# Products of zeros ahead of the transposes in the first block's attention

### What is the reference?

```python
def block(b, q0):
    t = q0 + jnp.arange(Q_BLOCK)
    ...
    s_c = jnp.einsum('qgrd,ngd->grqn', qn, k_cmp[b]) * scale
    p_c = masked_softmax(s_c, cmp_end[None, :] <= t[:, None])
    o_c = jnp.einsum('grqn,ngd->qgrd', p_c.astype(v_cmp.dtype), v_cmp[b])
    ...
    s_s = jnp.einsum('qgrd,gqkd->grqk', qr, ks) * scale
    p_s = masked_softmax(s_s, m_s[:, None])
    o_s = jnp.einsum('grqk,gqkd->qgrd', p_s.astype(vs.dtype), vs)
    ...
    o = g[..., 0:1] * o_c + g[..., 1:2] * o_s + g[..., 2:3] * o_w
    return o.reshape(Q_BLOCK, B_WIDTH)
```

### What does the change do?

In every round from 1 to the last that has scores, TensorE gets four products between the scores of group i and the transposes of group i - 1. Their weights are 128 x 128 zeros, and their moving operand is the same 128 columns of zeros taken four times, 512 columns, both as two-byte numbers over the constant that the kernel has. They write the score bank of group i - 1 that VectorE has just read, ahead of the scores of group i + 1 that overwrite it; for this they wait on `shifted`. No result depends on them.

```diff
+IDLE_PRODUCTS = 4
+
+
 def attention(prog, groups, mem):
...
+            def keep_busy(i):
+
+
+                pe.wait_ge(shifted, shifts[i])
+                for _ in range(IDLE_PRODUCTS):
+                    pe.matmul(psum[:, 2 * ((i + 1) % 2), :], zeros, spread(zeros.unsqueeze(1), 4, P), start=True, stop=True)
+
+            zeros = prog.const("zero").bitcast(BF16)[:, 0:P]
             for i in range(total + 2):
                 if i < total:
                     score(i, groups[i])
+                if 1 <= i < total:
+                    keep_busy(i)
                 if 1 <= i <= total:
                     turn(i - 1, groups[i - 1])
                 if i >= 2:
```

### Where does the old version spend its time?

One profiled execution on the slowest core, in us unless ns is written; L12 is line 12 of the kernel. 1 busy time (PEld: TensorE's weight loads), 2 busy tenths in 40 slices (PEclk: granted clock), 3 DMA queues, 4 the chain that ended last, 5 costly groups with the idle time before them and its releaser, 6 DMA issues. The chain is left out here.

```text
span 3805.9 us, 47912 instructions
## 1 busy us (share of the span) xinstructions
PE 3686.9 (97%) x20582; PEld 2739.2 (72%) x20582; DVE 713.6 (19%) x1588; ACT 521.8 (14%) x1277; POOL 168.8 (4%) x155
## 2 busy tenths in 40 slices
PE   8998999999899999999999989999999999999999
PEld 6756677776567676765775767568888888888886
DVE  1012300101410136332002462420110101101001
ACT  1012300100310133230102322210000000000000
POOL 0000000000000003010011030110000000000000
PEclk9997799999999999699999998999999999999999
DMA  6421044343234331133334111448778777787773
GB/s 273 166 107 78 33 166 164 135 161 134 83 138 158 122 125 55 46 138 157 150 125 160 67 56 51 185 192 297 275 276 297 273 294 281 273 296 276 285 289 146
DMA packets 57355, 664.52 MB, mean 175 GB/s; under 512 B 7904, under 2 KB 8544, under 8 KB 11520
## 3 DMA queue, kind: packets, MB, share of 16 engines
q1 hardware_dynamic: 52704, 651.25, 44.9%
q10 hardware_dynamic: 4512, 11.24, 0.8%
HBM read 661.42 MB, written 1.05 MB: 174 GB/s over the span
## 5 line engine op out<-in xcount | busy, mean ns | idle before, releaser
L3558 PEld LDWEIGHTS psum<-arena,ring 128*128 128x128 f32 x7168 | 834.7, 191 | 104.0 <-issue 102.4
L3558 PE MATMUL psum<-arena,ring 128*128 128x128 f32 x7168 | 836.3, 274 | 1.4 <-DVE arena L3684 1.4
L613 PE MATMUL psum<-xT_norm,ring 128*128 128x256 f32 x3520 | 769.8, 379 | 0.0
L613 PEld LDWEIGHTS psum<-xT_norm,ring 128*128 128x128 f32 x3520 | 669.5, 190 | 112.3 <-issue 23.9
L3566 PE MATMUL psum<-ring,arena 128*128 128x512 f32 x896 | 420.3, 593 | 0.0
L624 PE MATMUL psum<-ring,arena 128*128 128x512 f32 x880 | 386.6, 592 | 0.0
L624 PEld LDWEIGHTS psum<-ring,arena 128*128 128x128 f32 x880 | 167.2, 190 | 187.0 <-issue 184.1
L3679 DVE TENSOR_TENSOR arena<-arena,psum 128x128 f32<-128x128 f32 x224 | 64.9, 290 | 1083.1 <-ACT arena L3641 1083.0
L672 DVE TENSOR_TENSOR arena<-arena,psum 128x256 f32<-128x256 f32 x110 | 46.4, 422 | 1060.7 <-ACT arena L653 1060.7
L3566 PEld LDWEIGHTS psum<-ring,arena 128*128 128x128 f32 x896 | 153.5, 191 | 110.9 <-issue 110.9
L3641 ACT ACTIVATE arena<-psum 128x128 f32<-128x128 f32 x224 | 62.6, 279 | 1142.5 <-PE psum L3558 1142.5
(11 more groups left out here) (540 smaller groups left out, 2870.6 us busy)
## 6 DMA issues: line engine op xcount, KB each, us to landing
ring<-in_moe_w SPq DMA_DIRECT2D x224, 1536.0 KB, 6.2
ring<-in_ffn_w SPq DMA_DIRECT2D x50, 3072.0 KB, 10.1
ring<-in_merge_w SPq DMA_DIRECT2D x16, 2048.0 KB, 8.7
ring<-in_feat_w SPq DMA_DIRECT2D x12, 2048.0 KB, 8.2
ring<-in_ffn_w SPq DMA_DIRECT2D x15, 1024.0 KB, 10.3
ring<-in_ev_in_w SPq DMA_DIRECT2D x4, 2048.0 KB, 7.8
ring<-in_od_in_w SPq DMA_DIRECT2D x4, 2048.0 KB, 7.6
ring<-in_merge_w SPq DMA_DIRECT2D x8, 1024.0 KB, 11.7
```

The source lines that it names most:

```text
L613: last = pe.matmul(prog.psum[:, t, m * S:(m + 1) * S], wm[:, k, t * P:(t + 1) * P], prog.xT[:, k, :], start=(k == 0), stop=(k == KT - 1))
L3558: last = pe.matmul(psum[:, s % 2, x * P:(x + 1) * P], m[:, x, i, :], xg[:, i, :], start=(i == 0), stop=(i == KT - 1))
```

### What were the times without the change?

| | us |
|---|---|
| median of 3 runs | 3798.45 (3796.38 to 3802.89) |
| the profiled execution, its time | 3807.67 |
| span of the profile | 3805.9 |
| PE busy in the span | 3686.9 (97%) |
| PEld busy | 2739.2 (72%) |
| DVE busy | 713.6 (19%) |
| ACT busy | 521.8 (14%) |
| granted TensorE clock, mean of the span | 0.967 |

### What was predicted before the run?

The prediction took TensorE to carry the path through the first attention, setting the pace only where its clock is low. Its terms, 6 + 4 - 3 = 7 us saved, gave 3791.5 us, range 3782 to 3802.

### Did it help?

Change in run time: -0.31%.

The changed kernel took 3793.1 us (median of 19 runs, 3783.15 to 3803.75), the kernel before 3806.41 us (median of 19, 3792.21 to 3825.28). The ratio is 0.9969 with a 95% interval of 0.9955 to 0.9983, that is 11.8 us less (6.5 to 17.1), as 0.31% of 3806.41; the two medians as they stand differ by 13.3 us.

A forecast was written before the change was run, and what follows sets the result against it.

The forecast's parts named there:

- The zeros bring the clock back: First attention: products of zeros shorten TensorE's idle gaps and its clock returns from half to full, 6.2 to 5.0 us a group.
- The price of the zeros: Each group's four added 512-column products on TensorE: estimated at 0.87 us at full clock and 1.74 us at half clock.
- The long low stretch: First attention, 30.2 us at clock 0.50: about 4.9 groups at 5.0 us against 6.2, saving 6 us.
- The rounds ahead of it: First attention, earlier low stretches: about 4 us saved by shorter gaps; zeros at half clock or without waits cost about 3 us.
- The end behind the last zeros: First attention, the low 13.6 us at the end, behind the last call of the zeros: stays as it was.
- The second attention: The later attention, with five calls of the zeros: its effect was put at zero.
- The way to the other side: First attention: TensorE stays at half clock, some seven groups pay 1.74 us each, giving 3810 us; slower had chance 0.12.

### Why was the prediction right, and which of its sizes were off?

The forecast was 3791.5 us (3782 to 3802), a gain of 7 us on a kernel of 3798.45 us, the median of three runs; measured were 3793.1 us and a ratio of 0.9969 (0.9955 to 0.9983), 11.8 us less. The direction, the range and the mechanism held: the products of zeros kept TensorE's clock up (1.00 from 358 us to 404 us). The interval of the gain, 6.5 to 17.1 us, holds the forecast, at its lower end. That the time came within 1.6 us is in part luck: the kernel before took 3806.41 us in 19 runs, 8 us more than the forecast started from, and the gain, 13.3 us between the two medians, was 6 us larger than forecast. Faster by over 0.2% had the highest chance, 0.46; 0.31% lies there, though its interval (0.17% to 0.45%) begins just below.

A round, below, is one turn of the attention's loop on TensorE: the scores of one group, the transposes of the group before it, and the value products of the one before that. The first attention has zeros in its rounds 1 to 12. Where only one trace of the kernel before is named, it is the first of two.

**Main cause.** With four products of zeros of 512 columns in each round, TensorE's granted clock was 1.00 from 358 us to 404 us in the first attention, in the trace of the change; in the three traces without them it was 0.50 for 30 us or more of that attention, with TensorE busy nearly all the time and so setting the pace (29.20 of 30.20 us and 34.44 of 34.44 us in the two traces of the kernel before, 36.91 of 37.00 us with 16 columns). The same four products with 16 columns left the first attention at 83.45 us and the kernel at 0.9993 (0.9977 to 1.001) of its time; zeros of 512 columns in that attention alone brought its rounds 0 to 11 from 65.7 us to 53.5 us and the kernel to 0.9953 (0.9928 to 0.9977).

**The zeros bring the clock back: right.** With zeros in rounds 6 to 12 alone the clock was low until the first of them, at 383.04 us (0.50 from 378.00 us on), and full from about 386 us on (1.00 from 386.00 to 417.00 us), while in the three traces without zeros of 512 columns the low stretch lasted until 406.6 us or later. That is one trace, with 0.50 until the zeros came and full clock about 3 us behind them; by what rule the clock comes back is not shown. But the busy time of a profile isn't enough to tell that the clock will come back: in the second trace of the kernel before, TensorE shows 34.44 us of work in 34.44 us, at 0.50 throughout.

**The price of the zeros: right.** Forecast were 0.87 us for four at full clock and 1.74 us at half, from half the spacing of full-width products of the same 512 columns; the half was the author's estimate. Measured were 0.88 us (391.22 to 392.10) and 1.68 us (353.00 to 354.68).

**The long low stretch: the largest miss.** The forecast gave it 6 us: about 4.9 rounds at 5.0 us in place of 6.2. From the transposes of round 5 to the scores of round 10 it took 30.27 us before and 20.29 us with the change, 9.98 us less. The four whole rounds in it took 6.27 us on average before and 4.39 us with the zeros (4.13 to 4.64), so each saved 1.9 us and not 1.2. The forecast had left 0.4 us of the zeros' price on top of the 4.58 us of a round at full clock. But the two rounds that had taken 4.58 us on average before took 4.64 us with zeros: TensorE went through them without a break, so the zeros took up the time in which it had waited. And two rounds of the low stretch, with six transposes of 15 keys in place of eight of 128, took just 4.13 and 4.16 us with the zeros. How much the stretch gives also depends on how long the old kernel's clock stays low: rounds 7 to 11 took 28.16 us in one trace of before and 34.44 us in the other, and 22.71 us with the change.

**The rounds ahead of it: put too low as well.** Their gain was put at 4 us, with 3 us of cost for zeros at half clock or in rounds without a wait, 1 us net. They became 2.50 us shorter (26.28 to 23.78). Only round 1 had its zeros at half clock (1.89 us for the four), and as TensorE had waited 1.34 us there before, its transposes came only 0.5 us later (3.95 us behind the first scores in place of 3.42). From 358 us on the zeros ran at full clock (1.04 us for the four), and the idle time of 2.61 us that had ended in a fall (transposes of 1.94 us behind it) was 1.13 us and ended in none (1.06 us).

**The end behind the last zeros: put at nothing, 3.8 us shorter in the trace.** This can't be counted as an effect of the change. In seven traces the end took 15.5 to 16.2 us or 19.7 to 20.1 us; of two traces of the kernel before one had 19.99 us and one 15.47 us, and with zeros in the first attention alone it was 19.69 us.

**The second attention: put at nothing, 1.5 us longer.** It took 42.43 us before, 43.97 us with the change and 42.44 us with zeros in the first attention alone. The cost is in one place, at half clock and without a gap, where a stretch went from 6.29 to 8.10 us; the four products of zeros in it take 1.49 us of that. The zeros ahead of it had not kept the clock up over an idle time of 3.44 us for the probabilities (it was 0.50 in the last of it, from 1000.00 to 1001.38 us), and nothing shows them bringing it back sooner there: the low clock behind it lasted 5.4 us, against 3.5 us before.

**The sum.** Without the chance part of the end the traces give 9.98 + 2.50 - 0.12 - 1.54 = 10.8 us, the 0.12 us being what the two rounds with full clock already lost. That is near the 11.8 us of the timed runs, but by the choice of one pair of traces: against the second trace of the kernel before, the same sum is about 18 us. The two spans differ by 23.1 us, of which 11.6 us lie behind the second attention, in code that is the same in both; that stretch took 2724 to 2756 us in seven traces.

**The way to the other side** was that zeros don't bring the clock back and some seven groups pay 1.74 us each, for 3810 us. Zeros in the late rounds alone, where that would have shown at once, made the kernel faster, 0.9964 (0.9944 to 0.9985).

What stays open: why the end behind the last zeros is fast in some traces and slow in others. Zeros of 512 columns in the last rounds may have a part in it, which is not shown: in the three traces that have them TensorE waited 1.72 us ahead of the last transposes, and two of the three ends were slow; in three traces without them it waited 1.09 to 1.12 us and no end was slow, and in the first trace of before 2.46 us and the end was slow. Leaving the zeros out of the last rounds alone was not tried. The medians don't part the variants that have zeros in some rounds of the first attention alone from the whole change (0.9953 to 0.9969, with intervals that overlap).

### What carries over to other kernels?

Where an engine paces a stretch at a low granted clock, read first what its rounds take in a neighbouring stretch at full clock: if gaps appear there, filler work of about their size may cost next to nothing once the clock is up. Here rounds of 4.58 us took 4.64 us with 0.88 us of zeros in each, and with 16-column fillers in the same places the clock was 0.50 for 37 us. Put fillers only in those calls whose trace shows long low stretches; the second attention, whose middle rounds ran at full clock already (1.00 from 1017.91 to 1036 us), lost 1.5 us by them in its trace, too little for the medians to show. Judge such a change by its own stretches in several traces beside the medians, as the code behind both attentions differed by up to 32 us between traces here, more than the whole gain.

### What was not expected of the hardware?

A fall of the clock can outlast the idle time ahead of it by far. In the trace with zeros in rounds 1 to 5 alone an idle time of 1.88 us was followed by 17.97 us of work without a break at a mean clock of 0.53 (388.03 to 406.00 us), and in its second trace the kernel before stayed at 0.50 through 34.44 us without any idle time. Other falls were short: one in the trace with early zeros lasted 3.5 us. In the first trace of the kernel before the longest ended after 30.2 us with no change in the kind of work; with four products of 512 columns added to each round from the sixth on, the low stretch ended about 3 us behind the first of them.

Idle time of the same size doesn't always end in a fall. With zeros in rounds 1 to 5 alone, 1.09 us ahead of the transposes at 374.08 us did (they took 1.87 us), while with the whole change the same 1.09 us at 374.51 us did not (1.06 us). With zeros in all rounds of the first attention alone the clock fell at about 367.5 us, although TensorE had been at work without a break since 364.69 us, and was back 3.5 us later. The length of one gap doesn't tell whether the clock falls.
